# Attention scores: low-query products in half rows, bias rows in quarter rows, side by side

## The edit

The low query rows of both heads of a pair now lie under each other in one 128-row buffer (head 0 in rows 0 to 63, head 1 in rows 64 to 127), and so do the high key rows. The bias rows lie in a second one, four copies of six rows at rows 0, 32, 64 and 96: two for each head. PE makes the scores of two tiles together: four `kA` matmuls of 128 rows (and masks), then four of 64 rows on alternating halves, then four of 6 rows on the four quarters. Each head's scores have three matmuls where they had two. Both tiles' completion is told after their last matmul, at the end of the group. The number of operand loads of a head pair goes from 16 to 18. The routine for the score maxima keeps the old layout.

```diff
--- before.py
+++ after.py
@@ -307,9 +307,9 @@
 
                 sp.wait_ge(t_out, FROM + 16 * 2 * QC * NQK)
                 sp.wait_ge(row_out, 32 * QC)
-                for to, part in head_operands(K, dram, 0):
+                for to, part in attend_operands(K, dram, 0):
                     sp.dma_start(to, part).then_inc(heads_first, 16)
-                sp.wait_ge(heads_first, FROM + 16 * 16)
+                sp.wait_ge(heads_first, FROM + 16 * 18)
 
             @block.gpsimd
             def _(pool):
@@ -740,6 +740,30 @@
     return K["t_hi"][:, :, :].bitcast(F32), K["t_lo"][:, :, :].bitcast(F32)
 
 
+def bias_groups():
+
+    return [slice(32 * g, 32 * g + ROWS) for g in range(4)]
+
+
+def attend_operands(K, dram, pair, to=None):
+
+    kA, kB, qA, qB = to or first_heads(K)
+
+    def pair_rows(t, rows):
+        return dram[t][bass.ds(pair, 1), rows, :].rearrange("a p n -> p (a n)")
+
+    loads = []
+    for a in range(2):
+        rows = slice(a * HD, (a + 1) * HD)
+        loads += [(kA[0:HD, a], pair_rows("k_hi", rows)), (kA[HD:P, a], pair_rows("k_lo", rows)),
+                  (qA[0:HD, a], pair_rows("q_hi", rows)), (qA[HD:P, a], pair_rows("q_hi", rows))]
+    loads += [(kB[:, 0], pair_rows("k_hi", slice(0, P))), (qB[:, 0], pair_rows("q_lo", slice(0, P)))]
+    for g, group in enumerate(bias_groups()):
+        for to_rows, t in ((kB, "k_rows"), (qB, "q_rows")):
+            loads.append((to_rows[group, 1], dram[t][bass.ds(pair * 2 + g // 2, 1), :, :].rearrange("a p n -> p (a n)")))
+    return loads
+
+
 def head_operands(K, dram, pair, to=None):
 
     kA, kB, qA, qB = to or first_heads(K)
@@ -807,9 +831,9 @@
 
                     sp.wait_ge(row_out, FROM + 16 * H)
                     qB0 = first_heads(K)[3]
-                    for a in range(2):
-                        sp.dma_start(qB0[HD:CK, a], dram["q_rows"][a]).then_inc(first_in, 16)
-                    sp.wait_ge(first_in, FROM + 32)
+                    for g, group in enumerate(bias_groups()):
+                        sp.dma_start(qB0[group, 1], dram["q_rows"][g // 2]).then_inc(first_in, 16)
+                    sp.wait_ge(first_in, FROM + 64)
                 if_wide(sp, body)
 
             @block.tensor
@@ -917,8 +941,7 @@
         items.append(("den", NC - 1))
         slot_of = {item: r for r, item in enumerate(items)}
 
-        LOADS = 2 * 8
-        CK = HD + ROWS
+        LOADS = 18
 
         def left(i):
 
@@ -935,7 +958,7 @@
             def _(sp):
                 def load(pair):
                     sl = pair % 2
-                    for to, part in head_operands(K, dram, pair, (kA[sl], kB[sl], qA[sl], qB[sl])):
+                    for to, part in attend_operands(K, dram, pair, (kA[sl], kB[sl], qA[sl], qB[sl])):
                         sp.dma_start(to, part).then_inc(heads_in[sl], 16)
 
                 def load_v(pair):
@@ -1012,21 +1035,35 @@
                     else:
                         pe.wait_ge(mod_ready, FROM + n + 1)
 
+                def tile(i):
+                    pair, qc, j = steps[i]
+                    w0 = left(i)
+                    return pair % 2, w0, ring[slot_of["score", i] % NRING], slice(j * P, (j + 1) * P), slice(qc * CH + w0, (qc + 1) * CH)
+
                 def scores(i):
+
                     pair, qc, j = steps[i]
-                    sl, w0, r = pair % 2, left(i), slot_of["score", i]
-                    ks, qs = slice(j * P, (j + 1) * P), slice(qc * CH + w0, (qc + 1) * CH)
-                    out = ring[r % NRING]
-                    if i % PER == 0 and pair:
-                        pe.wait_ge(heads_in[sl], FROM + 16 * LOADS * ((pair + 1) // 2 if sl else pair // 2))
-                    slot_free(r)
-                    for a in range(2):
-                        nc.tensor.matmul(out[:, a, w0:CH], kA[sl][:, a, ks], qA[sl][:, a, qs], start=True, stop=False)
-                        if j >= TPC * qc:
-                            nc.tensor.matmul(out[:, a, w0:w0 + P], K["mask_rows"][:, :], K["big_ident"][:, :],
-                                             start=False, stop=False, skip_group_check=True)
-                        mm = nc.tensor.matmul(out[:, a, w0:CH], kB[sl][0:CK, a, ks], qB[sl][0:CK, a, qs], start=False, stop=True)
-                    mm.then_inc(filled, 1)
+                    for n in (i, i + 1):
+                        sl, w0, out, ks, qs = tile(n)
+                        if n % PER == 0 and pair:
+                            pe.wait_ge(heads_in[sl], FROM + 16 * LOADS * ((pair + 1) // 2 if sl else pair // 2))
+                        slot_free(slot_of["score", n])
+                        for a in range(2):
+                            nc.tensor.matmul(out[:, a, w0:CH], kA[sl][:, a, ks], qA[sl][:, a, qs], start=True, stop=False)
+                            if steps[n][2] >= TPC * qc:
+                                nc.tensor.matmul(out[:, a, w0:w0 + P], K["mask_rows"][:, :], K["big_ident"][:, :],
+                                                 start=False, stop=False, skip_group_check=True)
+                    for n in (i, i + 1):
+                        sl, w0, out, ks, qs = tile(n)
+                        for a in range(2):
+                            rows = slice(a * HD, (a + 1) * HD)
+                            nc.tensor.matmul(out[:, a, w0:CH], kB[sl][rows, 0, ks], qB[sl][rows, 0, qs], start=False, stop=False)
+                    for n in (i, i + 1):
+                        sl, w0, out, ks, qs = tile(n)
+                        for a in range(2):
+                            rows = bias_groups()[2 * a + n % 2]
+                            mm = nc.tensor.matmul(out[:, a, w0:CH], kB[sl][rows, 1, ks], qB[sl][rows, 1, qs], start=False, stop=True)
+                        mm.then_inc(filled, 1)
 
                 def weigh(i):
                     pair, qc, j = steps[i]
@@ -1062,7 +1099,6 @@
                 for i in range(0, NS + 2, 2):
                     if i < NS:
                         scores(i)
-                        scores(i + 1)
                     for n in (i - 2, i - 1):
                         if n >= 0:
                             weigh(n)
```

## What the kernel has to compute

```python
q = rms_norm(to_heads(q, H), q_gain)
k = rms_norm(to_heads(k, H), k_gain)
v = to_heads(v, H)
log_f = jax.nn.log_sigmoid((f + b_f).astype(jnp.float32))
cum = jnp.cumsum(log_f, axis=1).transpose(0, 2, 1)

def block(i, qi, ci):
    s = jnp.einsum('bhqd,bhkd->bhqk', qi, k).astype(jnp.float32) * scale
    s = s + ci[..., None] - cum[:, :, None, :]
    qpos = i * Q_BLOCK + jnp.arange(Q_BLOCK)
    p, _ = masked_softmax(s, kpos[None, :] <= qpos[:, None])
    return jnp.einsum('bhqk,bhkd->bhqd', p.astype(v.dtype), v)
```

## Where the time went without the edit

| | before |
|---|---|
| median of 3 runs | 2177.31 us (2175.11 to 2183.39) |
| profiled execution: its time, its span | 2172.22 us, 2170.1 us |
| PE busy over the span | 2053.3 us (95%) |
| VectorE (DVE), ScalarE (ACT) busy | 1277.7 us (59%), 823.3 us (38%) |
| scores, `kA` by `qA`: first and last start | 613.2 to 1190.3 us, 640 matmuls |
| scores, `kB` by `qB`: first and last start | 613.7 to 1190.4 us, 640 matmuls |
| value products, first and last start | 619.5 to 1192.7 us, 1280 records |

### One profiled run, no edit

One profiled execution on the slowest core, in us unless ns is written; L12 is line 12 of the kernel. 1 busy time (PEld: TensorE's weight loads), 2 busy tenths in 40 slices (PEclk: granted clock), 3 DMA queues, 4 the chain that ended last, 5 costly groups with the idle time before them and its releaser, 6 DMA issues. The chain is left out here.

```text
span 2170.1 us, 33228 instructions
## 1 busy us (share of the span) xinstructions
PE 2053.3 (95%) x10408; PEld 963.6 (44%) x10409; DVE 1277.7 (59%) x1301; ACT 823.3 (38%) x1007; POOL 371.2 (17%) x376
## 2 busy tenths in 40 slices
PE   6999999999989999999999899948999999999997
PEld 2554454444433333333333455534445444444543
DVE  4974434410049899898988556665444544366562
ACT  3544323311145555555555322223333333355351
POOL 1000110000016324431452000001111211111212
PEclk9999999999999999999999999958999999999999
DMA  7322222151162444324430353317564846488863
GB/s 283 98 69 88 87 53 97 58 142 49 50 171 60 108 99 119 73 71 96 117 116 2 102 191 111 112 43 280 151 196 114 258 139 192 116 279 276 278 212 68
DMA packets 135312, 283.47 MB, mean 131 GB/s; under 512 B 12523, under 2 KB 45299, under 8 KB 135094
## 3 DMA queue, kind: packets, MB, share of 16 engines
q1 hardware_dynamic: 117520, 230.20, 33.3%
q0 software_dynamic: 12048, 43.60, 8.6%
q10 hardware_dynamic: 5654, 8.47, 1.1%
HBM read 218.93 MB, written 63.31 MB: 130 GB/s over the span
## 5 line engine op out<-in xcount | busy, mean ns | idle before, releaser
L1098 ACT ACTIVATE prob<-ring 128x1024 f32<-128x1024 f32 (+1 forms) x320 | 272.6, 894 | 195.0 <-PE ring L1028 178.1
L1145 DVE TENSOR_TENSOR den<-den,prob 128x1024 f32<-128x1024 f32 (+3 forms) x256 | 324.6, 1268 | 35.0 <-ACT prob L1098 15.1
L1042 PE MATMUL ops<-prob,v 128*64 128x512 f32 (+3 forms) x1280 | 271.8, 544 | 10.2 <-ACT prob L1098 9.2
L1785 ACT ACTIVATE act_g<-gps 128x512 f32<-128x512 f32 x40 | 23.9, 598 | 417.1 <-PE gps L1730 417.0
L1730 PE MATMUL gps<-o_hi,x_hi 128*128 x640 | 154.3, 385 | 10.6 <-DVE o_hi L1808 8.0
L1730 PE MATMUL ups<-o_lo,x_hi 128*128 x640 | 151.2, 379 | 0.0
L1698 POOL DMA_INDIRECT out_dram<-ys,idx_to x39 | 62.6, 1605 | 514.2 <-DVE ys L1841 430.5
L1042 PEld LDWEIGHTS ops<-prob,v 128*64 128x64 f32 x1280 | 77.2, 136 | 142.4 <-issue 84.5
L516 PE MATMUL acc<-w_hi,u_hi 128*128 128x512 f16 x512 | 122.8, 383 | 1.9 <-ACT u_hi L388 1.1
L516 PE MATMUL acc<-w_hi,u_lo 128*128 128x512 f16 x512 | 121.0, 379 | 0.0
L516 PE MATMUL acc<-w_lo,u_hi 128*128 128x512 f16 x512 | 120.9, 379 | 0.0
(11 more groups left out here) (323 smaller groups left out, 3490.8 us busy)
## 6 DMA issues: line engine op xcount, KB each, us to landing
t_hi<-in_moe_w_gate_dram SPq DMA_DIRECT2D x16, 2048.0 KB, 9.3
t_lo<-in_moe_w_up_dram SPq DMA_DIRECT2D x16, 2048.0 KB, 14.5
down_stage<-in_moe_w_down_dram SPq DMA_DIRECT2D x16, 2048.0 KB, 7.7
ada_rows<-in_ada_w_dram SPq DMA_DIRECT2D x64, 256.0 KB, 2.7
w_stage<-in_fox_w_in_dram SPq DMA_DIRECT2D x12, 1024.0 KB, 7.3
vt<-in_x_dram SPq DMA_DIRECT2D x16, 512.0 KB, 4.8
s_v<-vt ACTq DMA_DIRECT2D x32, 256.0 KB, 2.0
v<-s_v SPq DMA_DIRECT2D x8, 1024.0 KB, 12.1
```

What stands on the lines that cost most here:

```text
L1042: mm = nc.tensor.matmul(ops[c % 2][rows, w0:CH], v[sl][:, j, rows], prob[i % NPROB][:, a, w0:CH], start=(j == 0), stop=(i == last_of[c]), ...
L1098: nc.scalar.activation(prob[n % NPROB][:, :, w0:CH], ring[r % NRING][:, :, w0:CH], ACT.Exp).then_inc(exp_done, 1)
L1145: nc.vector.tensor_tensor(d, d, pr, ALU.add).then_inc(den_step, 1)
```

## On the chip

About level: a run takes 0.31% more time than it did.

The changed kernel takes 2183.02 us (median of 20 runs, 2179.64 to 2189.66), the kernel before 2177.33 us (20 runs). The ratio is 1.0031, with a 95% interval of 1.0024 to 1.0038: 5 to 8 us slower.

A forecast was written before the change was run, and what follows sets the result against it. The prediction took PE to bound the attention stage and summed -28 us saved, +32 for new changes of array shape and +20 for late starts to about 24 us more: 2199 us, range 2166 to 2224.

The forecast's parts named there:

- What bounds: Attention stage: PE bounds, busy 71.52 of 72 us, so a key-tile pair's PE cost reaches the end nearly whole.
- The saving, 28 us: Low products and bias: matmuls side by side save 0.22, 0.16 or 0.05 us a tile pair, 28 us total.
- The changes of shape, 32 us: PE's array shape changes four times per tile pair instead of two; each new change costs 0.1 us, 32 us total.
- strongest way to the other side: PE array shapes differing only in rows change without a drain; 13 us saved, time near 2164 us; chance of faster 0.2.
- The late starts of neighbours, 20 us: Side-by-side matmul groups on PE end 0.05 to 0.15 us late, 32 us at worst, 20 us taken as part hides.

## Afterwards

### Why the prediction was wrong

The prediction said that the change would cost 24 us (2199 us, 2166 to 2224); it cost 5.7 us by the medians, and the kernel took 2183.02 us. The direction was right, and so were the saving and the price of a change of shape; the size was four times too large, because of one term of the sum, whose mechanism is not there.

**What bounds.** It said that PE bounds the attention stage and that each pair of key tiles counts nearly whole. That held for the most part: PE is busy 71.0 of 72 us after as well. But of the 1.08 us by which a head pair grew, PE's score blocks are 0.53 and a longer wait for ScalarE is 0.51, and where two more changes of shape made PE's blocks 4.2 us longer in a head pair, the head pair grew by 3.1.

**The saving, 28 us.** It said that the half-row and quarter-row matmuls would run two and four at a time and save 0.22, 0.16 and 0.05 us in pairs of 512/512, 512/384 and 256/128 columns. That held: four half-row matmuls take 0.54 us and four quarter-row ones 0.33 us, 0.11 us for a change of shape included in each, where four whole ones need 0.86 us. Beside the old layout in the same order of work, and with the 0.21 us for the changes of shape taken off, the three kinds of pairs save 0.21, 0.17 and 0.06 us, 27.5 us in all.

**The changes of shape, 32 us.** It read 0.09 us for the change from score matmuls to value products and 0.16 us for the way back, and took 0.1 us for each new one. With the same matmuls in an order that has two changes of shape more, a block grew by 0.211 to 0.213 us at each width: 0.106 us for one, 34 us for the 320 new ones. The size held, with some luck: the mean of its two readings would have given 40 us. Its strongest way to the other side, that shapes which differ only in rows change for nothing, fell by the same run, as these are changes between 128 and 64 rows. The 13 us that it gave to that case have no working; its own terms give 28, or 8 with the late starts.

**The late starts of neighbours, 20 us: the step that failed.** It took the 0.05 us between a 128-column matmul and its successor for the time that any matmul holds back the next, and so let side-by-side groups end 0.05 to 0.15 us late. But that 0.05 us is the time of the matmul's own 128 columns (512 columns take 0.215). In the trace of the changed kernel neighbours start 3 ns apart (895.455 and 895.458 us; the four quarters between 895.993 and 896.003): about 0.01 us in a pair, 2 us at most, where the term had 20. Without it the sum, with the measured price of a change, is -28 + 34 = +6 us, or 2183 us. That this meets the measured time so closely is luck in part, as the pieces below are not in it.

**What it left out.** Three smaller pieces, none in the sum. Once in each head pair the value products of a tile wait for their exponential, 1.21 us where it was 0.70: 0.5 us, 4 us in all. With the old layout in the new order of work the wait is 1.0 to 1.1 us, so more than half of its growth comes from the order; the rest was not taken apart. The low clock at the stage's start lasted 17.1 us for 10.2 in both traces of each kernel; over the first two head pairs its cost is within the scatter of the traces (1.4 to 4.1 us more, of which 2.2 would come without it), and its cause is open. In the other direction, grouping two tiles makes each score block 0.013 us shorter, 2 us in all.

**The main cause of the outcome.** Half and quarter rows side by side save 0.21 us of columns in a pair of wide tiles, and two more changes of the array's shape, at 0.106 us each, cost 0.21 us: the wide pairs, for which the change was made, come out even. The narrow pairs on the diagonal have only 0.05 to 0.16 us to save and pay the same 0.21. What shows it is the old layout put into the new order of work: with that alone the kernel took 2177.53 us (ratio 1.0006, 0.9997 to 1.0016), its block of a wide pair took 1.833 us, as with the new layout, and its narrow ones 0.046 and 0.153 us less than with it. Four of each in a head pair are 0.80 us, eight head pairs 6.4 us. The longer wait adds 4 us and the shorter blocks of the grouping take 2 back, which makes 8 us, at the upper end of the 5 to 8 us that were timed.

### What to carry to other kernels

Side-by-side matmuls save a multiple of their width, and each change of the array's shape costs a fixed time. Before splitting work into half and quarter rows, count the changes in one turn of the loop: here 0.106 us each, as much as 254 columns at 2.4 GHz, so two changes need over 508 saved columns in every turn, and the change saved 512 at best. Matmuls of 128 and of 70 rows follow each other without that price, and neighbours on different row groups start 3 to 7 ns apart, so late starts cost next to nothing here. By these prices, parts of the same shape should stand together over as many tiles as the buffers allow, and narrow tiles are better left in the shape that is already set; neither was run here. An order of work that tells another engine later can bring a wait of its own: in the place where ScalarE was late already, the new order made the wait 0.3 to 0.4 us longer in each head pair.

### What the runs showed of the hardware

- A change of the array's shape between 128 and 64 rows costs 0.106 us at the full clock, whether the neighbouring matmuls have 128 or 512 columns, and the weights of the new shape are not loaded ahead of it (load at 895.45 us, matmul at 895.455, the old shape's columns through at 895.36). Between 128-row and 70-row matmuls there is no such price: four of 128 rows take 0.88 us to the first of 70 rows, and 0.97 us to the first of 64.
- Matmuls on different halves or quarters of the rows start 3 ns apart. One on a free half started ahead of an earlier one that waited for its half (256 columns at 918.425 us, ahead of 128 columns at 918.537, against the program's order); in that kernel the neighbours start 6 to 7 ns apart.
- In an 8 us pause PE's granted clock fell to the lower level and stayed there for 10.2 us in the two traces of the old kernel, for 10.2 us and 3.4 us more in the one with its matmuls regrouped, and for 17.1 us in four traces with half and quarter rows; about 5 us of each lie in the pause. The cause is open.
